# Split activations stored as rows of tokens in reverse order

**Trace summary.** How to read it: one execution, slowest core, us unless ns; L and a number is a source line. 1 busy time by engine, 2 the same in 40 slices (tenths; PEclk the granted TensorE clock), 3 DMA queues, 4 the chain that set the end, 5 groups by cost and what they waited for, 6 DMA issues and landing times. The chain is left out here.

```text
span 4281.2 us, 66086 instructions
## 1 busy us (share of the span) xinstructions
PE 4220.8 (99%) x24994; PEld 3891.0 (91%) x24994; DVE 3370.4 (79%) x3918; ACT 1387.6 (32%) x1596; POOL 953.6 (22%) x848
## 2 busy tenths in 40 slices
PE   7999999999999999999999999999999999999998
PEld 6888888989989888888789999999999999999998
DVE  5776766888888845555898988977786989999996
ACT  4222222222222233123223666623333323333332
POOL 1212221100100020011121333344441222222223
PEclk9999999999999999999999999999999999999999
DMA  6888897798888996989844998999997989999995
GB/s 225 304 296 304 294 312 254 254 286 288 288 286 291 308 329 219 310 288 340 291 163 151 346 351 347 366 384 376 376 366 278 353 331 371 371 382 379 372 366 196
DMA packets 395180, 1326.29 MB, mean 310 GB/s; under 512 B 29472, under 2 KB 202528, under 8 KB 279360
## 3 DMA queue, kind: packets, MB, share of 16 engines
q1 hardware_dynamic: 298352, 892.67, 60.2%
q0 software_dynamic: 62224, 391.99, 23.3%
q10 hardware_dynamic: 34496, 40.37, 2.7%
HBM read 1130.49 MB, written 328.53 MB: 341 GB/s over the span
## 5 line engine op out<-in xcount | busy, mean ns | idle before, releaser
L1215 ACT ACTIVATE w_hi<-w_raw 128x2048 fp32r<-128x2048 f32 x432 | 826.2, 1913 | 1582.8 <-PE bank L878 1408.8
L1658 DVE TENSOR_TENSOR w_lo<-w_raw,w_hi 128x2048 fp32r<-128x2048 f32 x432 | 997.6, 2309 | 247.8 <-ACT w_hi L1215 244.7
L876 PE MATMUL bank<-x_split,w_hi 128*128 128x352 f32 (+1 forms) x3072 | 1063.1, 346 | 15.2 <-DVE w_lo L1658 14.6
L877 PE MATMUL bank<-x_split,w_hi 128*128 128x352 f32 (+1 forms) x3072 | 1060.9, 345 | 0.0
L878 PE MATMUL bank<-x_split,w_lo 128*128 128x352 f32 (+1 forms) x3072 | 1056.5, 344 | 0.0
L876 PE MATMUL bank<-x_hi,w_hi 128*128 128x264 f32 (+1 forms) x2688 | 863.8, 321 | 1.2 <-DVE kT L1707 1.2
L877 PE MATMUL bank<-x_lo,w_hi 128*128 128x264 f32 (+1 forms) x2688 | 862.8, 321 | 0.0
L878 PE MATMUL bank<-x_hi,w_lo 128*128 128x264 f32 (+1 forms) x2688 | 862.6, 321 | 0.0
L877 PE MATMUL bank<-x_split_o,w_hi 128*128 128x352 f32 x2048 | 657.0, 321 | 0.0
L876 PE MATMUL bank<-x_split_o,w_hi 128*128 128x352 f32 x2048 | 655.2, 320 | 0.8 <-DVE z_group L2089 0.8
L878 PE MATMUL bank<-x_split_o,w_lo 128*128 128x352 f32 x2048 | 654.5, 320 | 0.0
(11 more groups left out here) (333 smaller groups left out, 4186.9 us busy)
## 6 DMA issues: line engine op xcount, KB each, us to landing
v_rows<-v_blocks SPq DMA_DIRECT2D x128, 1024.0 KB, 10.5
w_raw<-u_blocks SPq DMA_DIRECT2D x128, 1024.0 KB
w_raw<-v_blocks SPq DMA_DIRECT2D x128, 1024.0 KB
w_raw<-w_proj SPq DMA_DIRECT2D x112, 1024.0 KB
u_raw_a<-u_blocks SPq DMA_DIRECT2D x99, 1024.0 KB, 8.4
u_rows<-u_turned_a SPq DMA_DIRECT2D x396, 256.0 KB, 5.6
g_scratch<-g_chunk SPq DMA_DIRECT2D x11, 2048.0 KB, 11.2
z_scratch<-z_stage POOLq DMA_DIRECT2D x112, 176.0 KB
```

The source lines that it names most:

```text
L876: pe.matmul(dst, whi, xhi, start=start, stop=False)
L877: pe.matmul(dst, whi, xlo, start=False, stop=False)
L1215: act.activation(WH[s][:, :], RAW[s][:, :], ACT.Copy).then_inc(w_hi, 1)
L1658: dve.tensor_tensor(WL[s][:, :], RAW[s][:, :], WH[s][:, :].bitcast(F32), ALU.subtract).then_inc(w_lo, 1)
```

**Starting point.**

- time, median of 3 runs: 4276.99 us (4272.01 to 4285.82)
- span of the profiled execution: 4281.2 us (a run by itself, with the profiler)
- busy PE / weight load / DVE / ACT: 4220.8 / 3891.0 / 3370.4 / 1387.6 us
- matmuls on `x_hi`, `x_lo`: 2688 of 512 columns, 5376 of 264
- matmuls on `x_split`: 3072 of 512 columns, 6144 of 352
- matmuls on `x_split_o`: 6144 of 352 columns
- ScalarE rounding a weight block, waiting for TensorE: 1408.8 us
- VectorE: lo part of a weight block, 432 times: 997.6 us, 2309 ns each

**Computes.**

```python
u = rmsnorm(h, norm1_w)
proj = u @ w_in + b_in                      # q, k, v, o, gates, GLU, branch gates
y_a = mlstm_branch(q, k, v, o, i_f, f_f, i_b, f_b, mlstm_norm_w, w_mlstm_out)   # ... @ w_out
y_b = conv_branch(glu, conv_w, conv_b, conv_ln_w, conv_ln_b, w_conv_out, b_conv_out)  # ... @ w_out
h = h + (sigmoid(g_a) * y_a + sigmoid(g_b) * y_b) @ w_o
# PEER: scores of rmsnorm(h) @ w_q choose 16 of 16384 experts per head and token
z = jnp.einsum('thed,td->the', expert_u[eidx], tb)
h = h + jnp.einsum('the,thed->td', gates * gelu(z), expert_v[eidx])
out = rmsnorm(h, final_norm_w)[:, N_META:]
```

**Change tried.** All split activations (`x_hi`, `x_lo`, `x_split`, `x_split_o`) become plain rows, one per tile, in which the last token comes first. ScalarE and VectorE write them, and TensorE and VectorE read them, through access patterns with a step of minus one element. The pieces and the interleaving of three tiles go. The numbers of freed tiles to wait for (`row_free`, `tile_free`) follow the new places, and VectorE's scaled lo part is one instruction in place of two.

```diff
--- before.py
+++ after.py
@@ -74,9 +74,7 @@
 XG = P // NX
 XP = P // XG
 NT = N3 - NX
-PIECE = 16
-ROWS = 12
-TILES = 3
+PIECE = 1
 PAIRS = XP + P
 VSLOT = 3
 X_FIRST, X_LAST, V_FIRST, V_LAST = 1, 24, 27, 119
@@ -248,36 +246,35 @@
     HG = place("h_rows", [P, KT, P], F32, r1 + 8 * GJ * NT)
     (OUT, ACC), e13 = lay(r2, [("out_sums", [P, KT, N3], F32), ("v_sums", [P, D], F32)])
     assert e13 <= dd
-    (XSO, VG1, VG2), e13 = lay(xh_at, [("x_split_o", [P, (2 * KT + TILES - 1) // TILES, 2, ROWS, TILES, PIECE], F32R),
-                                       ("v_row1", [P, D], F32), ("v_row2", [P, D], F32)])
+    (XSO, VG1, VG2), e13 = lay(xh_at, [("x_split_o", [P, 2 * KT, NT], F32R), ("v_row1", [P, D], F32), ("v_row2", [P, D], F32)])
     assert e13 <= raw_at
 
-    groups = (2 * KT + TILES - 1) // TILES
-    XS = place("x_split", [P, groups, 2, T // (2 * PIECE), TILES, PIECE], F32R, xh_at)
-    assert 4 * groups * T * TILES <= raw_at - xh_at
-
-    def piece_tile(x, kk, lo, n):
-        t = 2 * kk + lo
-        return x[:, t // TILES, :, 0:n // (2 * PIECE), t % TILES, :].rearrange("p i j e -> p j i e")
+    XS = place("x_split", [P, 2 * KT, T], F32R, xh_at)
+    assert 4 * 2 * KT * T <= raw_at - xh_at
+
+    def in_pieces(a):
+        return a.rearrange("p (q e) -> p q e", e=PIECE)
+
+    def from_end(row):
+
+        return in_pieces(row)[:, ::-1, :]
 
     def x_s(kk, lo, n=T):
-        return piece_tile(XS, kk, lo, n)
+        return from_end(XS[:, 2 * kk + lo, :])[:, 0:n // PIECE, :]
 
     def x_o(kk, lo):
-        return piece_tile(XSO, kk, lo, NT)
-
-    def in_pieces(a):
-        return a.rearrange("p (j i e) -> p j i e", i=2, e=PIECE)
+        return from_end(XSO[:, 2 * kk + lo, :])
+
+    def x_a(x, kt, c0=0, n=L):
+        return from_end(x[:, kt, :])[:, c0 // PIECE:(c0 + n) // PIECE, :]
 
     def row_free(kk):
-        end = 4 * T * TILES * ((2 * kk + 1) // TILES + 1)
-        return (end - 1) // (4 * L) + 1
+        return (4 * T * (2 * kk + 2) - 1) // (4 * L) + 1
 
     N_EARLY = sum(row_free(k) < KT for k in range(KT))
 
     def tile_free(kk):
-        end = 4 * 2 * ROWS * PIECE * TILES * ((2 * kk + 1) // TILES + 1)
-        return (TILES * ((end - 1) // (4 * T * TILES)) + TILES - 1) // 2 + 1
+        return (4 * NT * (2 * kk + 2) - 1) // (4 * T) // 2 + 1
 
     (ZG1,), e14 = lay(dd + 2 * row, [("z_group1", [P, GJ, NT], F32)])
     assert e14 <= dd + 8 * row
@@ -878,7 +875,7 @@
                 return pe.matmul(dst, wlo, xhi, start=False, stop=stop)
 
             def rows_of(kt, c0, n):
-                return XH[:, kt, c0:c0 + n], XL[:, kt, c0:c0 + n]
+                return x_a(XH, kt, c0, n), x_a(XL, kt, c0, n)
 
             def pieces_of(kt, c0, n):
                 return x_s(kt, 0, n), x_s(kt, 1, n)
@@ -918,12 +915,12 @@
             for kt in range(KT):
                 pe.wait_ge(x_lo, kt + 1)
                 for bank, c0 in ((A[2], 0), (A[3], HALF)):
-                    m = mm3(bank[0:32, 0:HALF], wgh[:, kt, :], wgl[:, kt, :], XH[:, kt, c0:c0 + HALF], XL[:, kt, c0:c0 + HALF],
+                    m = mm3(bank[0:32, 0:HALF], wgh[:, kt, :], wgl[:, kt, :], x_a(XH, kt, c0, HALF), x_a(XL, kt, c0, HALF),
                             kt == 0, kt == KT - 1)
                 if kt == KT - 1:
                     m.then_inc(g_rdy, 1)
                 wcol = slice(kt * P, kt * P + P)
-                m = mm3(bk[0][:, :], WH[0][:, wcol], WL[0][:, wcol], XH[:, kt, NM:L], XL[:, kt, NM:L], kt == 0, kt == KT - 1)
+                m = mm3(bk[0][:, :], WH[0][:, wcol], WL[0][:, wcol], *rows_of(kt, NM, T), kt == 0, kt == KT - 1)
             m.then_inc(w_used, 1)
 
             def c_columns():
@@ -1232,7 +1229,7 @@
             act.activation(rb1[:, HALF:L], A[1][:, 0:HALF], ACT.Sqrt, bias=col[:, EPSC, 0:1], scale=1.0 / D).then_inc(rt_rdy, 1)
             for kt in range(KT):
                 act.wait_ge(u_rdy, kt + 1)
-                act.activation(XH[:, kt, :], R1[:, kt, :], ACT.Copy).then_inc(x_hi, 1)
+                act.activation(x_a(XH, kt), in_pieces(R1[:, kt, :]), ACT.Copy).then_inc(x_hi, 1)
                 if kt == 8:
                     hi(16, 1, 1)
 
@@ -1688,9 +1685,9 @@
                                          ).then_inc(u_rdy, 1)
                 if kt >= 1:
                     dve.wait_ge(x_hi, kt)
-                    dve.tensor_tensor(XL[:, kt - 1, :], R1[:, kt - 1, :], XH[:, kt - 1, :].bitcast(F32), ALU.subtract).then_inc(x_lo, 1)
+                    dve.tensor_tensor(x_a(XL, kt - 1), in_pieces(R1[:, kt - 1, :]), x_a(XH, kt - 1).bitcast(F32), ALU.subtract).then_inc(x_lo, 1)
             dve.wait_ge(x_hi, KT)
-            dve.tensor_tensor(XL[:, KT - 1, :], R1[:, KT - 1, :], XH[:, KT - 1, :].bitcast(F32), ALU.subtract).then_inc(x_lo, 1)
+            dve.tensor_tensor(x_a(XL, KT - 1), in_pieces(R1[:, KT - 1, :]), x_a(XH, KT - 1).bitcast(F32), ALU.subtract).then_inc(x_lo, 1)
             lo(1, 1)
             dve.tensor_scalar(nbias[:, :], bias[:, 0:NB_A1], -1.0, None, ALU.mult).then_inc(nb_rdy, 1)
 
@@ -1914,10 +1911,8 @@
                     if scale is None:
                         dve.tensor_tensor(x_s(k, 1), in_pieces(src(k)), h, ALU.subtract).then_inc(x_lo, 1)
                     else:
-                        for i in range(2):
-                            o = dve.scalar_tensor_tensor(x_s(k, 1)[:, :, i, :], in_pieces(src(k))[:, :, i, :], col[:, scale, k:k + 1],
-                                                         h[:, :, i, :], ALU.mult, ALU.subtract)
-                        o.then_inc(x_lo, 1)
+                        dve.scalar_tensor_tensor(x_s(k, 1), in_pieces(src(k)), col[:, scale, k:k + 1], h, ALU.mult, ALU.subtract
+                                                 ).then_inc(x_lo, 1)
 
             def r2tile(k):
                 return R2[:, k, :] if isinstance(k, int) else R2[:, ds(k, 1), :].rearrange("p o t -> p (o t)")
```

**Effect.** The edit cost 1.2% of the run time.

The changed kernel takes 4327.16 us (median of 4 runs, 4319.27 to 4337.75) against 4279.44 us before (4 runs, 4272.01 to 4285.82): a ratio of 1.0117, 95% interval 1.0096 to 1.0138. It is slower by 48 us.

The account below looks back on a forecast made before the run. TensorE was taken as the bound; opposed reads were to free 57 us after paying for the lost pieces, weight loads taking some back, so 45 us was subtracted, giving 4232 us, range 4110 to 4325.

Parts of the forecast that it names:

- What bounds the kernel: Wherever the change acts, TensorE is the bound, busy 200.00 of 200 us, so the pace of reading split activations counts.
- Opposed directions should collide less: Moving reads of split products, turned against weight loads, collide less: 30 us where pieces were read, 27 us on plain rows.
- The 12 us set aside for weight loads: Weight loads, with DMA 0.91 busy in the last stage, take back some of the 57 us freed; 45 us subtracted.
- The price of the pieces: In stages reading pieces, these were worth about 2.5 ns per 512 columns; falling to plain-row pace costs 30 us.
- The strongest rival, indifference to direction: Every split product falls to plain-row pace, costing 30 us in stages with pieces; about 4307 us, no separate chance given.
- The other rival: A step of minus one is read element by element, costing hundreds of us; chance one in ten.
- What was said of the writes, and of the places freed: ScalarE and VectorE writes: one op for two on 16 tiles, a few us at most, mostly hidden; overwrite moments hardly move.

**Why the prediction was wrong.**

**What bounds the kernel: right.** TensorE sets the time throughout. The span grew by 39.4 us in the profiled execution and TensorE's busy time by 46.8 us; ScalarE's waits for TensorE grew from 1408.8 to 1523.9 us.

**Opposed directions should collide less: wrong, and the step that failed.** The prediction took the time that a product needs beyond its columns for collisions of two streams that both ascend, weight load and moving read, and counted on a gain of 5 ns for each 512 columns from turning one of them around: enough to pay for the loss of the pieces and leave 57 us, 45 us of it net. The sign of this term was wrong. Turning only the sign of the step back to plus one, in the changed kernel, brought it from 4327.2 to 4296.4 us: reading backwards costs 31 us of the 48 us lost. That is the main cause of the measured outcome. The 12 us set aside for weight loads were not put to the test, as nothing came free. At a granted clock of 1.00, 512 columns of an output projection took 232.9 ns backwards and 226.2 ns in token order; 352 columns in the last stage took 161.8 and 159.6 ns. With the pieces kept and only read backwards, the kernel took 4402.3 us, 125 us more than before.

**The price of the pieces: the total roughly right, the reading for 512 columns wrong.** The prediction held that pieces save 2.5 ns for each 512 columns, and 1.8 ns for 352, 30 us in all. For 512 columns it compared plain rows in stage A (231.7 ns) with pieces in a projection (229.2 ns), and so two tensors in different places. In the same stage plain rows in token order took 226.2 ns and the pieces 228.0 ns: there the pieces cost time. They pay for 352 columns, 157.7 against 159.8 ns in the z stage and 158.2 against 159.6 ns in the last stage. By the medians, plain rows in token order cost 19 us (4296.4 against 4277.4 us), the other part of the 48 us. That rows lie differently is enough for a difference like the one the prediction built on: with rows 2112 B apart, as in stage A, in place of 2048 B, the same projection took 230.3 ns in place of 226.2 ns.

**The strongest rival, indifference to direction at about 4307 us: near in size, not what happened.** The kernel that has only lost the pieces took 4296.4 us, and direction came on top. The other rival, that a step of minus one is read element by element at a cost of hundreds of microseconds, did not occur either.

**What was said of the writes, and of the places freed: right.** A backwards write took ScalarE 622 ns and VectorE 685 ns, as before to 1 ns, and one instruction of 744 ns in place of two of 478 ns for the 16 scaled tiles saved 16 x 212 ns, 3.4 us of VectorE's time. In a stretch of 140 us without any write of these tiles the pace was 232.9 against 228.0 ns, so the loss needs no writes. The first write of `x_split` began 8.2 us before the last product of stage A in the kernel before and 8.3 us before it in the changed one, so the moments at which tiles may be overwritten did hardly move.

**What the sum of the losses is.** In the profiled executions stage A took 3.5 us more, the projections, queries and z 12.5 us, the last stage 23.3 us. Against plain rows in token order, whose stages end at 1473.1 us and last 1807.7 and 989.2 us, reading backwards costs 3.5, 14.7 and 13.7 us. In the second of these the pace by the starts of all products of 512 columns went from 226.9 to 233.3 ns, 19.7 us over 3072 of them, the z products gave 1.4 us back (160.3 to 160.1 ns), and about 3.5 us less went into waits and other matmuls. The loss of the pieces, read in the same way, is -6 us for 512 columns (228.9 to 226.9 ns), +15 us in z (157.9 to 160.3 ns) and +11 us in the last stage (158.2 to 160.0 ns): 20 us, against 19 us by the medians. The spans of these two profiled executions differ by 7.4 us only, as the one before had its clock halved for about 20 us in the z stage, and the other for 3.4 us, and the latter execution took 4290.1 us where the median of its kernel is 4296.4 us.

**What stays open.** Why a step of minus one slows the moving read was not shown. The runs leave two readings: a price of the backwards step itself, which other delays hide in part, or an alignment of the moving read against the weight load that is worse in one direction than in the other. For the second speaks that the price moved with the layout (14.2 ns for 512 columns with pieces, 6.7 ns with tight rows, 2.3 ns with wide rows), that it was nil in the z stage with plain rows and 8.8 ns there with pieces, and that it is uneven among the three products of the last stage: after w_hi x_lo the next start came 7.1 ns later backwards, after w_hi x_hi 1.2 ns sooner. For the first speaks that as a whole kernel backwards was the slower in all three pairs. Whether weight loads have a part in it was not tried.

**What to carry to other kernels.**

Where TensorE is the bound, the layout of the moving operand is part of its pace: under one granted clock, products of 512 columns took between 226.2 and 242.2 ns here, 7%, from layout and direction alone. A reason for such a difference should not be drawn from two stages that read different tensors; change the one property in the same stage, and read the count of matmuls in a fixed window. Keep a step of plus one unless a run shows otherwise, and try a layout as a whole: a to and fro between two halves of a tile alone took 4392.2 us and the interleaving of three tiles alone 4334.3 us, while the two together took 4277.4 us. Before comparing the lengths of stages, look at the granted clock and at the waits in them: here they hid some 12 us of slower z products.

**What was not expected of the hardware.**

- Two float32r streams of 512 columns, equal in length and clock, differ in pace by the sign of the step alone: 226.2 ns and 232.9 ns. 512 columns at 2.4 GHz are 213.3 ns, so even the best layout is 6% above. The Trainium skill, on the page "TensorE: Matmul & The Clock Gate" in the section "Wait — 56ns, not 53.3ns?", has back-to-back matmuls start N over 2.4 GHz plus about 2.5 ns apart, 215.7 ns for N = 512. No product of 512 columns of the split activations came to that here, the shortest distance between two starts being 223 ns; the measured means of 226.2 to 242.2 ns decide.
- Pieces of 16 tokens with three tiles interleaved and a to and fro between two halves are at 4277 us, the interleaving alone at 4334 us, the to and fro alone at 4392 us, plain rows in between at 4296 us. The page "SBUF — State Buffer" of the Trainium skill, in the section "Door 1: The DMA port swizzle (why `[64,N]` ≈ `[32,N]`)", says that accesses run at full bandwidth as long as at least two in a row hit the same line of 16 bytes, and that each crossing to a new line has a price. All the layouts here read 16 or more neighbouring elements of 4 bytes in a row, four to such a line, in either direction, and so cross equally often; by that rule they would all have one pace, and the runs show 7% between them.
- ScalarE and VectorE are indifferent to the sign of the step in this form: 622 and 685 ns for 128x512 both ways.
